# Half of three u tiles multiplied between the last adaLN blocks, their weight splits moved ahead

**Profiler page.** One profiled execution on the slowest core, in us unless ns is written; L12 is line 12 of the kernel. 1 busy time (PEld: TensorE's weight loads), 2 busy tenths in 40 slices (PEclk: granted clock), 3 DMA queues, 4 the chain that ended last, 5 costly groups with the idle time before them and its releaser, 6 DMA issues.

```text
span 1167.7 us, 16173 instructions; the slowest of 8 cores (1142.5 to 1167.7 us)
## 1 busy us (share of the span) xinstructions
PE 1003.7 (86%) x6274; PEld 671.4 (58%) x6274; DVE 836.4 (72%) x1375; ACT 557.8 (48%) x720; POOL 152.2 (13%) x255
## 2 busy tenths in 40 slices
PE   1579969999899998999889668399999999997794
PEld 0237657777677867888545434255555555553452
DVE  7356547887998878946822417988888888875788
ACT  1122324654565562221233605367777777764672
POOL 3242211212112101111413120000000000000000
PEclk9977988999999999999977979799999999999997
DMA  9999997898798777656585967999999999998993
GB/s 276 327 342 333 293 307 225 267 270 273 234 292 293 254 233 253 204 197 259 179 246 174 282 211 237 338 332 329 341 328 327 341 323 329 341 326 260 332 328 117
DMA packets 92620, 325.55 MB, mean 279 GB/s; under 512 B 12464, under 2 KB 15696, under 8 KB 90888
## 3 DMA queue, kind: packets, MB, share of 16 engines
q1 hardware_dynamic: 53504, 194.46, 50.7%
q0 software_dynamic: 34288, 125.86, 33.5%
q10 hardware_dynamic: 4752, 4.20, 1.6%
HBM read 319.94 MB, written 4.52 MB: 278 GB/s over the span
## 4 chain that ended last, share of the span: by engine, by line
PE 52%; DMA 23%; DVE 14%; ACT 4%; issue 3%; another core or an unknown queue 1%; POOL 1%; ACTq 1%; SPq 0%; DVEq 0%; POOLq 0%
PE psb L683 8%; DMA adr<-ada 8%; PE psb L684 8%; PE psb L1304 7%; PE psb L1306 7%; PE psb L1305 6%; PE psb L409 6%; DMA rawx<-wst 5%; DVE wlo L381 5%; DMA raw<-wst 4%; DMA rawr<-wst 3%; ACT whi L375 2%; DMA rawm<-wst 2%; DMA b_d<-Bb 1%; DVE own_h L932 1%
## 5 line engine op out<-in xcount | busy, mean ns | idle before, releaser
L381 DVE TENSOR_TENSOR wlo<-rawx,whi 128x1024 fp32r<-128x1024 f32 x131 | 156.4, 1222 | 36.4 <-ACT whi L375 35.6
L381 DVE TENSOR_TENSOR wlo<-raw,whi 128x1024 fp32r<-128x1024 f32 x109 | 132.4, 1221 | 67.8 <-ACT whi L375 67.3
L409 PE MATMUL psb<-adr,scT 128*32 128x512 f32 x768 | 112.8, 669 | 60.2 <-DMA adr<-ada 55.0
L394 POOL DMA_DIRECT2D adr<-ada x192 | 103.0, 543 | 447.5 <-PE psb L409 392.0
L375 ACT ACTIVATE whi<-rawx 128x1024 fp32r<-128x1024 f32 x131 | 135.2, 1056 | 48.8 <-DMA rawx<-wst 37.4
L375 ACT ACTIVATE whi<-raw 128x1024 fp32r<-128x1024 f32 x109 | 114.7, 1058 | 81.5 <-DMA raw<-wst 39.6
L683 PE MATMUL psb<-xhi,whi 128*128 128x256 f32 x400 | 122.3, 306 | 8.3 <-DVE wlo L381 8.3
L1304 PE MATMUL psb<-whi,rhi 128*72 128x512 f32 x256 | 104.5, 408 | 16.5 <-DVE wlo L381 14.9
L684 PE MATMUL psb<-xlo,whi 128*128 128x264 f32 x400 | 116.3, 291 | 0.0
L683 PEld LDWEIGHTS psb<-xhi,whi 128*128 128x128 f32 x400 | 77.7, 194 | 66.8 <-issue 57.9
L684 PE MATMUL psb<-xhi,whi 128*128 128x264 f32 x400 | 116.0, 290 | 0.0
(11 more groups left out here) (312 smaller groups left out, 1752.6 us busy)
## 6 DMA issues: line engine op xcount, KB each, us to landing
adr<-ada POOLq DMA_DIRECT2D x192, 512.0 KB, 7.1
rawx<-wst SPq DMA_DIRECT2D x131, 512.0 KB, 18.6
raw<-wst SPq DMA_DIRECT2D x109, 512.0 KB, 8.2
rawr<-wst SPq DMA_DIRECT2D x72, 512.0 KB, 18.3
rawm<-wst SPq DMA_DIRECT2D x35, 512.0 KB, 19.0
xrow<-x SPq DMA_DIRECT2D x4, 1024.0 KB, 16.1
rawa<-wst SPq DMA_DIRECT2D x7, 512.0 KB, 5.9
B<-b_d ACTq DMA_DIRECT2D x96, 32.0 KB, 5.0
```

The source lines that it names most:

```text
L381: nc.vector.tensor_tensor(wlo[W_SLOT[g]][:, :], raw[RAW_SLOT[g]][:, :], whi[W_SLOT[g]][:, :].bitcast(F32), ALU.subtract).then_inc(S("w_lo" ...
L394: e.dma_start(adr[ADA_SLOT[n]][:, :, :].rearrange("p k n -> p (k n)"), a["ada"][n]).then_inc(S(f"adr{ADA_SLOT[n]}"), 16)
L409: mm = nc.tensor.matmul(ps[4][32 * j:32 * j + 32, :], scT[:, k, c0:c0 + 32], adr[ADA_SLOT[n + j // 2]][:, j % 2, :], start=k < 4 and m <= ...
```

**Old kernel.**

- median of 3 runs: 1167.31 us (1162.12 to 1168.46)
- profiled execution, its own time: 1169.5 us
- span of its slowest core (core 3): 1167.7 us
- spans of the eight cores: 1142.5 to 1167.7 us
- TensorE busy, share of the span: 1003.7 us, 86%
- VectorE busy: 836.4 us, 72%
- ScalarE busy: 557.8 us, 48%
- 100 to 150 us: TensorE busy, granted clock, DMA share: 48.56 of 50 us, 0.96, 0.96
- 150 to 180 us: the same: 18.74 of 30 us, 0.82, 0.91
- 180 to 200 us: the same: 20.00 of 20 us, 0.93, 0.75

**Task.**

```python
mod = (jax.nn.silu(c) @ w_ada + b_ada).reshape(bsz, N_MOD, 1, D_MODEL)
shift1, scale1, gate1, shift2, scale2, gate2 = (mod[:, i] for i in range(N_MOD))
h = _layer_norm(x) * (1 + scale1) + shift1
proj = h @ w_in                                   # q, k, v, f_logit, u
...
ssm, h_re, h_im = _s5(u, h0, a_re, a_im, log_dt, b_re, b_im, c_re, c_im, d_skip, w_glu, b_glu)
```

**Change tried.** The product of a tile's half can be made in parts. Blocks 8 to 11 of tiles 0, 1 and 2 are multiplied behind adaLN blocks 56, 58 and 60, and blocks 12 to 15 at the old place after the last sum. What stood between the eight blocks of such a half (adaLN products of the second group) is gathered behind the last four, two places at each. On ScalarE and VectorE the splits of slots 3 to 5 stand ahead of part 6, where before that of slot 3 stood between parts 6 and 7, and those of slots 4 and 5 behind the last modulation.

```diff
 EARLY_AT = [40, 46, 52]
+EARLY_AT2 = [56, 58, 60]
...
-        def proj_mm(e, c, s, between):
+        def proj_mm(e, c, s, between, part=range(8)):
...
+            late = s == 1 and c < EARLY
...
-            for k8 in range(8):
+            for k8 in part:
...
-                between(g, k8)
+                if not late:
+                    between(g, k8)
+                elif k8 >= 4:
+                    between(g, 2 * k8 - 8)
+                    between(g, 2 * k8 - 7)
...
             modulate_high(e, 2)
+            for g in range(EARLY, 2 * EARLY):
+                w_high(e, g)
             ada_part(e, 6)
-            w_high(e, EARLY)
             ada_part(e, 7)
             modulate_high(e, 3)
-            for g in range(EARLY + 1, 2 * EARLY):
-                w_high(e, g)
...
                 if n in EARLY_AT:
                     proj_mm(e, EARLY_AT.index(n), 0, between)
+                if n in EARLY_AT2:
+                    proj_mm(e, EARLY_AT2.index(n), 1, between, range(4))
             ada_sum(e, ADA1 - 1)
             for c, half in TILES[EARLY:]:
-                proj_mm(e, c, half, between)
+                proj_mm(e, c, half, between, range(4, 8) if c < EARLY else range(8))
...
             modulate(e, 2)
+            for g in range(EARLY, 2 * EARLY):
+                w_low(e, g)
             ada_bias(e, 6)
-            w_low(e, EARLY)
             ada_bias(e, 7)
             modulate(e, 3)
-            for g in range(EARLY + 1, 2 * EARLY):
-                w_low(e, g)
```

**Effect.** The edit cost 0.61% of the run time.

The changed kernel takes 1176.03 us (median of 13 runs) against 1167.31 us before. Runs in which the cores of one die show a lower granted clock than the others (of the change's, one of 1213.22 us at 0.83) are in the medians, but not in the ratios. The ratio of the runs is 1.0061, with a 95% interval of 1.0035 to 1.0086: it is slower, by about 7 us. Two later comparisons of the same pair gave 1.0057 (1.0024 to 1.0090) and 1.0058 (1.0030 to 1.0087).

A forecast was written before the change was run, and what follows sets the result against it. A chain across engines, not TensorE's work, was taken to bound this stretch. VectorE's chain 1.5 us later, with up to 2 us returned by TensorE's clock, netted about 1 us slower, 1168.5; forecast 1169 us, range 1162 to 1176.

The forecast's parts named there:

- The splits of slots 3 to 5 ahead of part 6: ScalarE and VectorE order: slot 5 lands near 134.5, so part 6 is copied near 135.5 us, 6.5 us late.
- The SSM powers start 15 us later: Behind the last modulation: powers start near 158.4 us instead of 143.39; split of u done 13.2 us later, near 171.6.
- The early B stores are worth nothing: SyncE queue: stores leave some 12 us earlier, but gain nothing because VectorE's chain becomes the last wait.
- VectorE's chain takes over as the last wait: Ahead of the first SSM product: this chain ends 1.5 us later, moving that product from 177.24 to about 178.7 us.
- TensorE only loses slack: TensorE ahead of the first SSM product: it loses its slack, but also the 4 us idle stretch.
- the 12 early blocks as 8.9 us: TensorE ahead of the last sum: 12 blocks stand there and take about 8.9 us.
- TensorE's clock: Behind the new idle stretch it may cost 2 us more; losing the old idle stretch returns up to 2 us.
- The slower way: adaLN loads, bunched into the second halves of three tiles, come late: 1176 us; slower by over 0.5% had chance 0.23.

**Why the prediction was off in size: TensorE came last, not VectorE.**

The change costs 0.6% because it opens two idle stretches on TensorE at once, and only one of them is made up by shorter waits elsewhere. Means over the eight cores, 126 to 190 us: the waits for parts 6 and 7 grew from 1.4 to 9.1 us, the wait for the last modulation from 0 to 3.8; the waits for adaLN loads fell from 8.4 to 5.9, that for the third u tile from 2.2 to 0. In sum TensorE was idle for 18.7 us instead of 12.1. The granted clock fell from 0.905 to 0.838, but part of that is in the idle time itself (0.63 from 128.2 to 135.3 us on the profiled core), where no matmul ran; while matmuls ran, the lower clock took 6.3 us of full clock instead of 4.6, so 1.7 us more, by an estimate from the clock record. The first SSM product moved 9.4 us (177.8 to 187.2, medians of the cores), the last one 7.9, and the end about 7 (ratio 1.0061).

With either new wait taken away, beside the change under the same conditions, the cost is gone: with part 6 ahead of the split of slot 5 the kernel took 1170.2 us, with tile 0 left whole behind the last sum 1170.0, the change 1177.2 and the kernel before 1170.6. TensorE's idle time was 12.6 and 13.0 us in the first two, 19.3 in the change and 12.9 in a second trace of the kernel before. Why the other waits shrink is argued: a TensorE that comes later finds more of the loads landed.

The forecast was 1169 us in a range of 1162 to 1176, with a chance of 0.23 for slower by over 0.5%. The direction was right, the size was not: about 1 us was forecast and about 7 came, 1176.03 us, at the upper end of the range. That end stood for late adaLN loads, which were not the cause, so that it was met is luck.

Step by step, what the prediction said:

- The splits of slots 3 to 5 ahead of part 6 make it wait for the load of slot 5, 6.5 us. Right: on the profiled cores the copy moved by 6.2 us, from 128.6 to 134.75 us, and by 7.9 on the median core (128.7 to 136.6). The prediction's own times for it, 128.50 and 135.5 us, are 7.0 apart. In the chain of waits the load stands with its whole 5.84 us:

```profile
126.76 1.15 DVE wlo L382
127.93 5.84 DMA raw<-wst
133.81 0.94 issue
134.75 0.59 ACT gpart L420
135.38 1.94 PE psb L410 x8
```

  The Trainium skill, "DMA: Bandwidth & Descriptors", section "Rules for kernel authors", advises to issue a DMA early, compute, and wait on its semaphore late. The trace agrees: this load starts when the split of slot 3 frees its buffer (127.93 us), the change put its consumer right behind, and part 6 was copied only at 134.75 us.

- The SSM powers start 15 us later. Nearly right: 15.6 us on the profiled cores (143.39 to 158.95), 16.6 in the medians (143.9 to 160.5).

- The early B stores are worth nothing, as VectorE's chain is last by then. The outcome held in the change, the path only in part. The stores left 13.3 us earlier on the profiled cores, but the B loads went out later, at 166.8 us for 163.6 (medians): the split of slot 6, ahead of them on ScalarE, waited for TensorE (7.22 us on the profiled core), a wait that the prediction did not have. There the twelve B loads were issued by 171.92 us, and VectorE's split of u was done at 172.12, when the copies of the u rows began: VectorE's chain was last on ScalarE, as said, by 0.2 us. With part 6 put first the third u tile was ready at 176.4 us, with tile 0 left whole at 177.6, before at 177.6 (medians), though the SSM powers started 11 and 13.5 us later than before. What the early stores were worth there no run shows by itself.

- VectorE's chain takes over as the last wait and moves the first SSM product by 1.5 us, to 178.7; TensorE only loses slack. This is the step that failed. VectorE's chain came on the profiled core about when it was said to, with the split of u done at 172.12 us for 171.6 and the third u tile ready at 179.08, but TensorE arrived only at 186.57. The sum counted the 12 early blocks as 8.9 us ahead of the last sum (they took 10.6, most of the first four at half rate) and gave TensorE nothing for what they left behind: before, it multiplied these blocks while the last modulation ran; now it had nothing to do there for 3.8 us. The same work was moved from a stretch that hid a wait to one that hid none. This is that stretch before, in the timelines of TensorE (from this first product it multiplies to 150.9 us without a pause) and of VectorE:

```profile
135.62 0.36 PE L683 MATMUL psb<-xhi,whi 128*128 128x256 f32 x1
```

```profile
136.07 2.71 DVE L508 TENSOR_SCALAR xv<-xv,modT 128x512 f32<-128x512 f32 x8
138.68 2.53 DVE L513 TENSOR_TENSOR xlo<-xv,xhi 128x520 fp32r<-128x520 f32 x4
```

- TensorE's clock may cost 2 us behind the new idle stretch and gives up to 2 back, since the idle time ahead of the SSM product goes. The cost was right: from 135.38 to 141.70 us eight adaLN matmuls and four blocks took 6.3 us, the same again at full clock, to 145.79, took 4.1. The return did not come: the slow stretch of before behind the SSM product (5.3 us at a granted clock of 0.50) went, but two others came, from 157.35 and 181.94 us, behind idle times of 3.8 and 2.5 us. The Trainium skill, "TensorE: Matmul & The Clock Gate", section "What's actually happening", states the two levels, 1.2 GHz after idleness and 2.4 GHz when busy. The trace agrees: eight adaLN matmuls take 1.94 us at 135.38 and 1.07 us at 141.70.

- The slower way: the bunched adaLN loads come late, 1176 us. Its time was met, its mechanism was not. Waits for these loads became shorter ahead of the first SSM product (8.4 to 5.9 us), and with part 6 put first they were as long as in the change (6.0 and 6.1 us) while the cost was gone. With the loads spread away from the half tiles the kernel took 1.0159 of the time before, since they then held TensorE up behind (13.2 us of waits from 190 to 410 us, for 3.0 in the change and 3.6 before).

The share of these loads in the chain rose from 8% to 13% all the same: in the chain a load counts from the product that freed its buffer, also while TensorE still multiplies. One of them has 7.18 us in it from 164.33 us on, in which TensorE stood idle for 3.1. The idle time in the waits view is what it cost.

What stays open: with part 6 put first the first SSM product was still 3.3 us later than in the first trace of the kernel before (181.1 for 177.8 us) and the kernel not measurably slower. Where those 3 us went was not followed; the last SSM product was 1.4 us later.

**What to carry to other kernels.**

Work that stands behind a dependency may be there to cover it: before moving matmuls forward, ask what the engine will do in the stretch that they leave. Work that waits for a load, placed ahead of a short step that other engines wait for, hands that wait on to all of them. Two new waits can each fit in the slack and not fit together, so one run for each part, beside the whole change under the same conditions, tells more than the sum of their sizes.

**What the runs showed of the hardware.**

An idle stretch cost more than its length: on the profiled core of the change, 3.8 us of idle TensorE were followed by matmuls at a granted clock of 0.50 (1.2 GHz) from 157.4 to 160.8 us, and 2.5 us at 179 to 182, behind waits of 0.95, 2.12 and 0.90 us, by more of them from 182 to 188 us. After the wait of 2.12 us at 169 us it ran on at full rate (1.07 us for the next eight matmuls).

The adaLN loads have little room. Moving five of 48 pairs out of three half tiles into the slots behind raised TensorE's waits for them from 3.0 to 13.2 us between 190 and 410 us (means of the cores, the change as first profiled and the kernel with the loads spread), and the last SSM product came at 433 us instead of 416.
